# A decoder layer's expert sum on eight cores: three halved rows at the end, a table load moved, two matmuls for the convolution's statistics

## The chip, the cores and the metric

The kernel runs on all 8 cores of one Trainium2 chip. Each core computes 64 of the 512 positions, with no exchange between them. The metric is the device time of the slowest core in microseconds, the median of several runs.

## The reference

One layer for 512 positions (16 learned meta tokens stand ahead of them), width 1024, all in float32:

```
hn = RMSNorm(h);  p = hn @ W_in -> c_q | c_kv | k_rope | B | C | u
attn = latent attention(c_q, c_kv, k_rope), 8 heads, causal
conv = B * causal depthwise convolution of 3 taps (C * u)
h = h + W_out(concat(RMSNorm(attn), RMSNorm(conv)))
h = h + PEER(RMSNorm(h));  y = RMSNorm(h)
```

PEER: eight heads each score 128 + 128 keys, take the 16 best of either side, of their sums the 16 best, and so choose 16 of 16384 experts. With x the normed position, u[e] and v[e] the expert's two vectors of 1024 and g the softmax of the 16 sums, the head adds the sum over e of g[e] * gelu(u[e] . x) * v[e].

## The kernel before

**The front.** x and w_first come in eight parts. ScalarE squares a part of x, VectorE multiplies x by the gain and adds the squares into `total` (lines 880 to 887), TensorE multiplies. The positions' sums of squares are then matmuls of `total` with a column of ones (lines 375 to 384): four blocks of 128 positions, the last 16 positions twice, the core's own 64 positions twice for the column `VAR_OWN`, and for the column `VAR_HALO` the own 64 positions once more and twice the 32 from the halo's start. `stats_done` lets VectorE form the variances (line 890 on), ScalarE their roots, VectorE the inverses. ScalarE scales c_q into `cqn`, loads the exponential's table with a call on a single element (`bring_table(ACT.Exp)`, line 694), copies the turned c_q into `cqT` once `cq_turned` is reached, and then copies q through `q_nope`, `q_nopeT` and `q_parts`. TensorE meanwhile projects q (it needs w_uq and `cqT`), makes scores, and fits the convolution's gates (`conv_cu`, `conv_b`) between. Every weight load is issued by SyncE in one order written out by hand; it holds back `w_out_att` and what follows until `q_done`, and the last three parts of w_query until `gates_done` is 2.

**The experts.** A core has 64 positions and 8 heads, so 128 partitions hold 64 positions of two heads, and there are 4 pairs of heads with 16 experts each: 64 rows. A row is one indirect transfer issued by GpSimd (line 828): for each partition the 8 KB of one expert, u in the first half and v in the second, 1.05 MB in all, into one of 14 slots of `ring`. From row 14 on an issue waits until the row 14 before it has been added (`v_added`).

Rows are worked on in groups (`GROUPS`): seven of eight, and then, before the change, (56..59), (60, 61) and (62, 63). For each group:
- VectorE makes a dot product of u with x for each row as it lands (`dot_rows`, line 1122); behind the last one of the group it signals `part_dotted`.
- ScalarE takes the gelu of the group (`gelu_of`), VectorE multiplies by the gate (`weigh`, line 1130), ScalarE makes a diagonal matrix of each row's 64 weights (`diag_of`; six slots).
- TensorE multiplies v by the diagonal and adds into PSUM (`add_rows`, by the helper of line 347): two halves of 512 columns, on two halves of the array at once, each as two matmuls. `v_added` counts rows.
- VectorE and ScalarE meanwhile search the experts of the next pairs (groups 0 to 2).

TensorE has after the last but one group a filler, `keep_warm(HALF_D)`: a matmul of 512 columns whose result nobody reads.

**The tail.** The last `TAIL` rows come in two halves: first the u halves of all of them (line 838, h = 0), then the v halves of all but the last, and last the v half of the last row in two quarters of 2 KB for each partition (line 845). An issue of a u half waits for its slot as a whole row does. After the last row ScalarE squares and sums the result, a matmul adds the two halves, and root, inverse, scaling and the store of 256 KB follow.

Of the kernel before, what the change touches and what calls it, by code (L numbers as in the profile page):

```python
# [22 lines left out]
TOK = T // CORES  # L23
HALO = 2
OWN = TOK + HALO
QUAD = 32
# [28 lines left out]
VAR_X, VAR_OWN, VAR_HALO, VAR_C, VAR_Q = 0, KTILES, KTILES + 1, KTILES + 2, 2 * KTILES + 2  # L55
NVAR = VAR_Q + 1

PART = 8
PARTS = TOPK // PART
ROWS = PAIRS * TOPK  # L60
SLOTS = 14
TAIL = 2
WSLOTS = 6

V_G1, V_GQ, V_GKV, V_GA, V_GC, V_G2 = 0, 8, 10, 11, 15, 19
# [5 lines left out]


GROUPS = [(a, a + PART) for a in range(0, ROWS - PART, PART)]
GROUPS += [(ROWS - PART, ROWS - 4), (ROWS - 4, ROWS - TAIL), (ROWS - TAIL, ROWS)]


def row_at(n):
# [15 lines left out]
def build_program(nc):  # L93
    f32, f32r, u32 = mybir.dt.float32, mybir.dt.float32r, mybir.dt.uint32
    ALU, ACT, AX = mybir.AluOpType, mybir.ActivationFunctionType, mybir.AxisListType
# [17 lines left out]
    with ctx:  # L113

        def sb(stack, name, shape, dt=f32):
            return stack.enter_context(nc.sbuf_tensor(name, shape, dt))
# [5 lines left out]
        iota, ones = small[:, V_IOTA:V_IOTA + 128], small[:, V_ONE:V_ONE + 1]  # L122
# [23 lines left out]
        expert = sb(ctx, "expert", [128, PAIRS, TOPK], u32)  # L146
        half_row = sb(ctx, "half_row", [128, 2, TAIL], u32)
        quarter_row = sb(ctx, "quarter_row", [128, 2], u32)
# [20 lines left out]
        front = ExitStack()  # L169
# [12 lines left out]
        total = sb(norming, "total", [128, XPAD])  # L182
# [15 lines left out]
        o_lat = sb(front, "o_lat", [128, HEADS * TOK])  # L198
        taps = sb(front, "taps", [128, 2, 4, TOK])
        first_taps = sb(front, "first_taps", [128, CONV_W + 2, 4, HALO])  # L200
        mixed = sb(front, "mixed", [128, 4, TOK])
        mixed_sq = sb(front, "mixed_sq", [128, 2, 4, TOK])
        mixed_g = sb(front, "mixed_g", [128, 2, 4, TOK])
# [19 lines left out]
        def bank(i, half):  # L223
            return Q[i][:, 512 * half:512 * half + 512]
# [15 lines left out]
        def sem(name):  # L240
            return ctx.enter_context(nc.semaphore(name))
# [15 lines left out]
        sq_added, final_spread, final_ready = sem("sq_added"), sem("final_spread"), sem("final_ready")  # L257
        constants_set, pads_set, sq_ready, x_ready, total_ready = (
            sem("constants_set"), sem("pads_set"), sem("sq_ready"), sem("x_ready"), sem("total_ready"))
        cq_done, stats_done, kv_done = sem("cq_done"), sem("stats_done"), sem("kv_done")  # L260
        cq_squared, kv_squared, var_ready, root_ready, inv_ready = (
            sem("cq_squared"), sem("kv_squared"), sem("var_ready"), sem("root_ready"), sem("inv_ready"))
        cqn_ready, cq_turned, cqT_ready, q_done, q_copied, q_rotated = (
# [78 lines left out]
        def _(pe):  # L342
# [3 lines left out]
            def mm(out, lhsT, rhs, start, stop):  # L346
                return nc.tensor.matmul(out, lhsT, rhs, start=start, stop=stop)  # L347
# [10 lines left out]
            for k in range(KD):  # L358
                pe.wait_ge(x_ready, k + 1)
                pe.wait_ge(wfirst_loaded[k], 16)  # L360
                for narrow in (k % 2 == 1, k % 2 == 0):
                    if narrow:
                        last = mm(bank(1, 0)[0:TOK, 0:QL], x[:, k, HALO:OWN], w_first[:, k, 0:QL], k == 0, k == KD - 1)
# [4 lines left out]
                    for t in range(KTILES - 1):  # L368
                        to = bank(0, t // 3)[:, (t % 3) * (KVL + ROPE):(t % 3 + 1) * (KVL + ROPE)]
                        last = mm(to, x[:, k, 128 * t:128 * (t + 1)], w_first[:, k, QL:], k == 0 and t % 3 == 0, k == KD - 1 and t >= 2)  # L370
# [6 lines left out]
                mm(bank(1, 1)[:, t:t + 1], total[:, 128 * t:128 * (t + 1)], ones, True, True)  # L377
            for a in (0, TOK):
                mm(bank(1, 1)[a:a + TOK, KTILES - 1:KTILES], total[:, T:XPAD], ones, True, True)
                mm(bank(1, 1)[a:a + TOK, VAR_OWN:VAR_OWN + 1], total[:, HALO:OWN], ones, True, True)  # L380
            mm(bank(1, 1)[0:TOK, VAR_HALO:VAR_HALO + 1], total[:, HALO:OWN], ones, True, True)
            for a in (TOK, TOK + QUAD):
                last = mm(bank(1, 1)[a:a + QUAD, VAR_HALO:VAR_HALO + 1], total[:, 0:QUAD], ones, True, True)
            last.then_inc(stats_done, 1)

            def conv_cu(ks):
# [30 lines left out]
            for j in range(2):  # L417
                last = nc.tensor.transpose(bank(3, 1)[:, TOK * j:TOK * (j + 1)], cqn[:, 128 * j:128 * (j + 1)], ident[0:TOK, 0:TOK])
# [4 lines left out]
            for t in range(4):  # L423
                last = nc.tensor.transpose(bank(1, 0)[:, 128 * t:128 * (t + 1)], c_nat[:, t, :], ident)
# [6 lines left out]
            for k in range(2):  # L431
                mm(bank(2, 0)[0:TOK, :], cqT[:, k, :], w_uq[:, k, 0:HEADS * NOPE], k == 0, k == 1)
                last = mm(bank(2, 1)[TOK:, 0:HEADS * ROPE], cqT[:, k, :], w_uq[:, k, HEADS * NOPE:], k == 0, k == 1)
# [11 lines left out]
            for j in range(4):  # L445
                last = nc.tensor.transpose(bank(3, 1)[:, TOK * j:TOK * (j + 1)], q_nope[:, 128 * j:128 * (j + 1)], ident[0:TOK, 0:TOK])
# [7 lines left out]
            for i in range(PAIRS):  # L454
                last = mm(bank(2, 0)[:, 128 * i:128 * (i + 1)], w_uk[:, i, :], q_nopeT[:, i].rearrange("p a t -> p (a t)"), True, True)
# [3 lines left out]
            for h in range(HEADS):  # L459
                last = nc.tensor.transpose(bank(2, 1)[:, TOK * h:TOK * (h + 1)], parts_of(q_parts[TOK:, h]), ident[TOK:, TOK:])  # L460
# [78 lines left out]
            for h in range(HEADS):  # L539
                a = 64 * (h % 2)  # L540
                last = mm(bank(0, 0)[a:a + 64, TOK * (h // 2):TOK * (h // 2 + 1)], w_uv[:, VDIM * h:VDIM * (h + 1)],
                          o_lat[:, TOK * h:TOK * (h + 1)], True, True)
# [78 lines left out]
            for k in range(KD):  # L621
                for a in (0, TOK):
                    last = mm(Q[0][a:a + TOK, 128 * k:128 * (k + 1)], hT[:, k, :], ident, True, True)
            last.then_inc(x2_done, 1)
            for half in range(2):
                a = 64 * half
# [38 lines left out]
        def _(sc):  # L665
# [3 lines left out]
            def bring_table(f):  # L669

                act(table[:, :], eps[:, :], f)
# [19 lines left out]
            act(root[:, :], var[:, :], ACT.Sqrt).then_inc(root_ready, 1)  # L691
            sc.wait_ge(inv_ready, 1)
            act(cqn[:, :], bank(1, 0)[0:TOK, 0:QL], ACT.Copy, scale=inv[0:TOK, VAR_Q:VAR_Q + 1]).then_inc(cqn_ready, 1)
            bring_table(ACT.Exp)
            sc.wait_ge(gains_loaded, 16)
            sc.wait_ge(cq_turned, 1)
            for j in range(2):
                last = act(cqT[:, j, :], bank(3, 1)[:, TOK * j:TOK * (j + 1)], ACT.Copy, scale=small[:, V_GQ + j:V_GQ + j + 1])
# [6 lines left out]
            for a in range(2):  # L705
                rows = slice(NOPE * a, NOPE * (a + 1))
                last = act(q_nopeT[rows, :, a, :], bank(3, 1)[rows, 0:PAIRS * TOK].rearrange("p (i t) -> p i t", t=TOK), ACT.Copy)
            last.then_inc(q_nopeT_ready, 1)
            sc.wait_ge(q_rope_ready, 1)
            act(q_parts[TOK:, :, 0], q_rot[TOK:, 2].unsqueeze(2).broadcast_to([TOK, HEADS, 2, ROPE]), ACT.Copy).then_inc(q_high_ready, 1)  # L710

# [137 lines left out]
        def _(dve):  # L849
            steps = [0]  # L850
            V = nc.vector
# [27 lines left out]
            for k in range(KD):  # L879
                dve.wait_ge(sq_ready, k + 1)  # L880
                V.tensor_scalar(x[:, k, 0:L], x[:, k, 0:L], vec(V_G1, k), None, ALU.mult).then_inc(x_ready, 1)  # L881
                if k:
# [3 lines left out]
                    last = V.tensor_tensor(total[:, 0:L], sq[:, 0] if k == 1 else total[:, 0:L], sq[:, k % 2], ALU.add)  # L886
                    last.then_inc(sq_added if k < KD - 1 else total_ready, 1)


            dve.wait_ge(stats_done, 1)  # L890
            chain(V.tensor_scalar(var[:, 0:VAR_C], bank(1, 1)[:, 0:VAR_C], 1.0 / D, EPS, ALU.mult, ALU.add))
            chain(V.tensor_scalar(eps_var[:, :], var[:, 0:KTILES + 1], EPS, None, ALU.mult))
# [12 lines left out]
            for p, a, b, src in raw_keys:  # L905
                src = src[p, 0:(KVL + ROPE) * (b - a)].rearrange("p (t f) -> p t f", f=KVL + ROPE)[:, :, 0:KVL]
                last = V.tensor_tensor(c_nat[p, a:b], src, inv[p, VAR_C + a:VAR_C + b].unsqueeze(2).broadcast_to(list(src.shape)), ALU.mult)
            last.then_inc(c_ready, 1)
            for p, a, b, src in raw_keys:
                src = src[p, 0:(KVL + ROPE) * (b - a)].rearrange("p (t f) -> p t f", f=KVL + ROPE)[:, :, KVL:]  # L910
                last = V.tensor_tensor(k_rot[p, 0, a:b], src, inv[p, VAR_X + a:VAR_X + b].unsqueeze(2).broadcast_to(list(src.shape)), ALU.mult)
# [69 lines left out]
            for j in range(4):  # L981
                last = V.tensor_scalar(taps[:, 0, j, HALO:], zT[:, j, HALO:TOK], vec(V_CW, j), vec(V_CB, j), ALU.mult, ALU.add)
            chain(last)
            for n in range(1, CONV_W):
                for j in range(4):
                    last = V.scalar_tensor_tensor(taps[:, n % 2, j, HALO:], zT[:, j, n + HALO:n + TOK], vec(V_CW, 4 * n + j),
                                                  taps[:, (n - 1) % 2, j, HALO:], ALU.mult, ALU.add)
# [10 lines left out]
            for n in range(CONV_W):  # L998
                last = V.tensor_tensor(first_taps[:, n], zT[:, :, n:n + HALO], over_halo(V_CW + 4 * n), ALU.mult)
# [231 lines left out]
```

## Time and profile before

| | us |
|---|---|
| median of 3 runs (lowest, highest) | 293.29 (293.23, 293.8) |
| the profiled execution, in all | 293.99 |
| its span on the slowest core, core 1 | 292.2 |
| spans of the 8 cores | 289.6 to 292.2 |
| TensorE busy | 178.5 (61%) |
| VectorE busy | 154.1 (53%) |
| ScalarE busy | 67.6 (23%) |
| GpSimd busy | 63.8 (22%) |

The profile is of one execution, on its slowest core. PE is TensorE's matmuls, PEld its weight loads, DVE VectorE, ACT ScalarE, POOL GpSimd and SP SyncE; L347 is a line of the kernel, here the helper that makes most matmuls, and L667 the one that makes all of ScalarE's instructions. `out<-in` names the buffers. Busy time of TensorE is modelled from starts. A time in brackets behind an instruction is how long its engine stood still before it, and after the arrow what ended that.

### The profile page before, as it was taken

What the parts mean: (1) busy time and instruction counts of PE and PEld (TensorE: products, weight loads), DVE (VectorE), ACT (ScalarE), POOL (GpSimd) and SP (SyncE); (2) the same over time, 40 slices, a digit from 0 to 9 for tenths busy, and PEclk for the clock granted to TensorE, in tenths of its full rate; (3) what the DMA queues carried; (4) which work ended last, traced back from release to release, by engine and by line L of the source; (5) the groups of instructions that cost most, each with busy time, mean ns of one, the idle gap of its engine ahead of it and who ended that gap; (6) DMA issues with size and microseconds to landing.
All of it is one profiled execution on the core that took longest, in us unless ns stands there. A gap on an engine that the chain in (4) does not pass through costs nothing.

```text
span 292.2 us, 2953 instructions; the slowest of 8 cores (289.6 to 292.2 us)
## 1 busy us (share of the span) xinstructions
PE 178.5 (61%) x994; PEld 85.2 (29%) x994; DVE 154.1 (53%) x465; ACT 67.6 (23%) x174; POOL 63.8 (22%) x73
## 2 busy tenths in 40 slices
PE   7999999999932207952982760292085038009684
PEld 3785545657620102530261210120021012002121
DVE  3546656352844338946974894533433443353451
ACT  2336236312300203043005520200030030003114
POOL 0000000000476002700540270064027007204100
PEclk9999999999975555885687585566558559755889
DMA  6999999999999999999999999999999999999960
GB/s 132 303 302 308 335 330 317 333 327 325 320 334 330 326 345 321 329 342 334 340 331 334 336 339 330 339 343 341 330 332 331 335 338 340 334 338 336 325 223 38
DMA packets 15811, 92.22 MB, mean 316 GB/s; under 512 B 2098, under 2 KB 3378, under 8 KB 7092
## 3 DMA queue, kind: packets, MB, share of 16 engines
q0 software_dynamic: 9520, 67.11, 68.0%
q1 hardware_dynamic: 6276, 24.92, 27.1%
q8 instruction: 8, 0.13, 0.2%
q14 instruction: 7, 0.06, 0.1%
HBM read 91.77 MB, written 0.26 MB: 315 GB/s over the span
## 4 chain that ended last, share of the span: by engine, by line
DMA 51%; PE 34%; DVE 5%; ACT 3%; POOL 3%; issue 2%; DVEq 0%
DMA ring<-experts,expert 51%; PE Q L347 32%; DVE ring L1122 3%; POOL ring L828 3%; ACT w_diag L667 1%; PE Q L486 1%; ACT acts L667 1%; DVE weight L1130 1%; PE Q L411 0%; DVE topi L1050 0%; PE Q L562 0%; ACT junk L667 0%; ACT L667 0%; PE Q L460 0%; PE Q L439 0%
## 5 line engine op out<-in xcount | busy, mean ns | idle before, releaser
L347 PE MATMUL Q<-ring,w_diag 128*64 128x512 f32 x256 | 79.5, 788 | 91.9 <-ACT w_diag L667 91.9
L1122 DVE CUSTOM_DVE_ANT_0 ring<-ring,Q 128x1024 f32<-128x1024 f32 x64 | 77.2, 1220 | 89.0 <-DMA ring<-experts,expert 84.8
L828 POOL DMA_INDIRECT ring<-experts,expert x62 | 58.5, 943 | 190.7 <-PE Q L347 105.6
L347 PEld LDWEIGHTS Q<-ring,w_diag 128*64 128x64 f32 x256 | 22.3, 179 | 146.6 <-ACT w_diag L667 111.9
L347 PE MATMUL Q<-wq,hT 128*64 128x128 f32 x256 | 21.3, 295 | 11.9 <-issue 11.9
L667 ACT ACTIVATE acts<-dots,ss 128x8 f32<-128x8 f32 (+2 forms) x10 | 3.0, 299 | 106.7 <-DVEq L1125 106.7
L667 ACT ACTIVATE w_diag<-small_t,weight 128x64 f32<-128x64 f32 x64 | 17.9, 338 | 18.8 <-PE Q L347 15.6
L347 PEld LDWEIGHTS Q<-wq,hT 128*64 128x64 f32 x256 | 16.9, 147 | 16.5 <-issue 16.5
L347 PE MATMUL Q<-w_conv,x 128*32 128x512 f32 (+1 forms) x96 | 16.6, 600 | 0.0
L667 ACT ACT_TABLE_LOAD x12 | 15.4, 1283 | 0.9 <-PEq L1226 0.7
L347 PE MATMUL Q<-w_first_t,x 128*128 128x160 f32 (+2 forms) x96 | 14.1, 324 | 0.0
L347 PEld LDWEIGHTS Q<-w_first_t,x 128*128 128x128 f32 (+1 forms) x96 | 10.9, 171 | 3.6 <-issue 2.7
L667 ACT ACTIVATE q_sb<-Q,ss 128x128 f32<-128x128 f32 x8 | 2.9, 367 | 38.4 <-remote 30.3
L881 DVE TENSOR_SCALAR x<-x,small_t 128x528 f32<-128x528 f32 x8 | 4.0, 495 | 8.2 <-ACT sq L667 8.2
L667 ACT ACTIVATE sq<-x 128x528 f32<-128x528 f32 x8 | 5.1, 643 | 11.1 <-DMA x<-x_cols 8.7
L347 PE MATMUL Q<-junk 128*128 128x512 f32 x8 | 5.9, 911 | 1.5 <-DVE junk L863 1.5
L347 PEld LDWEIGHTS Q<-w_conv,x 128*32 128x32 f32 (+1 forms) x96 | 4.9, 118 | 6.0 <-issue 3.7
L838 POOL DMA_INDIRECT ring<-experts,half_row x3 | 2.8, 936 | 16.3 <-PE Q L347 16.1
L1122 DVE DVE_READ_ACCUMULATOR2_ANT dots<- 128x1 f32 x64 | 5.3, 83 | 0.0
L594 PE MATMUL Q<-small_t,q_sb 128*128 128x128 f32 x8 | 2.9, 365 | 3.4 <-issue 1.8
L667 ACT ACTIVATE probs<-shifted,row_neg 128x528 f32<-128x528 f32 x4 | 2.9, 735 | 7.6 <-DVE row_neg L959 7.6
L347 PE MATMUL Q<-cT,q_lat 128*128 128x264 f32 x16 | 4.4, 399 | 0.0
(200 smaller groups left out, 180.6 us busy)
## 6 DMA issues: line engine op xcount, KB each, us to landing
wq<-w_query SPq DMA_DIRECT2D x4, 2048.0 KB, 24.0
w_conv<-w_conv SPq DMA_DIRECT2D x12, 512.0 KB, 16.1
x<-x_cols SPq DMA_DIRECT2D x8, 264.0 KB, 7.5
w_out_conv<-w_out SPq DMA_DIRECT2D x1, 2048.0 KB, 24.3
w_out_att<-w_out SPq DMA_DIRECT2D x1, 2048.0 KB, 28.5
w_first_t<-w_first SPq DMA_DIRECT2D x8, 208.0 KB, 7.6
ring<-experts,expert POOLq DMA_INDIRECT x62
w_uq_t<-w_uq SPq DMA_DIRECT2D x1, 768.0 KB, 11.7
```

The costliest lines, as they stand in the source:

```text
L347: return nc.tensor.matmul(out, lhsT, rhs, start=start, stop=stop)
L486: nc.tensor.transpose(bank(2, 0)[:, 128 * t:128 * (t + 1)], probs[:, i % 2, 128 * t:128 * (t + 1)], ident)
L594: nc.tensor.transpose(turned_query(side), q_sb[:, side, :], ident).then_inc(query_turned, 1)
L667: return nc.scalar.activation(to, src, f, **kw)
L828: nc.gpsimd.indirect_dma_start(ring[:, n % SLOTS, :], None, experts_d, bass.IndirectOffsetOnAxis(ap=expert[:, p, j:j + 1], axis=0)).then_i ...
L838: nc.gpsimd.indirect_dma_start(ring[:, n % SLOTS, D * h:D * (h + 1)], None, halves_d, bass.IndirectOffsetOnAxis(ap=half_row[:, h, i:i + 1] ...
L881: V.tensor_scalar(x[:, k, 0:L], x[:, k, 0:L], vec(V_G1, k), None, ALU.mult).then_inc(x_ready, 1)
L1122: V.tensor_tensor_reduce(out=ring[:, i % SLOTS, 0:D], in0=ring[:, i % SLOTS, 0:D], in1=Q[0][:, :], scale=1.0, scalar=0.0, op0=ALU.mult, op ...
L1130: V.scalar_tensor_tensor(weight[:, p, part], acts[:, p, part], gate_inv[:, p:p + 1], gate[:, p, part], ALU.mult, ALU.mult).then_inc(weight ...
```

## The change

`TAIL` becomes 3, and the last eight rows form two groups, (56..60) and (61..63), where there were three. The u halves of rows 61 to 63 come first, then the v halves of 61 and 62, then the two quarters of 63. The filler follows the group (56..60), which is now the last but one.

ScalarE's call that loads the exponential's table moves from behind `cqn` to behind `q_nopeT`, ahead of `q_parts`.

VectorE copies the own 64 columns of `total` twice side by side, and the own 64 and twice the 32 of the halo side by side, into `arranged`; two matmuls of 128 columns then give the columns `VAR_OWN` and `VAR_HALO`, in place of five narrower ones. TensorE waits for the copies with a new semaphore.

```diff
-TAIL = 2
+TAIL = 3
...
-GROUPS += [(ROWS - PART, ROWS - 4), (ROWS - 4, ROWS - TAIL), (ROWS - TAIL, ROWS)]
+GROUPS += [(ROWS - PART, ROWS - TAIL), (ROWS - TAIL, ROWS)]
...
+        arranged = sb(front, "arranged", [128, 2, 128])
...
                 mm(bank(1, 1)[a:a + TOK, KTILES - 1:KTILES], total[:, T:XPAD], ones, True, True)
-                mm(bank(1, 1)[a:a + TOK, VAR_OWN:VAR_OWN + 1], total[:, HALO:OWN], ones, True, True)
-            mm(bank(1, 1)[0:TOK, VAR_HALO:VAR_HALO + 1], total[:, HALO:OWN], ones, True, True)
-            for a in (TOK, TOK + QUAD):
-                last = mm(bank(1, 1)[a:a + QUAD, VAR_HALO:VAR_HALO + 1], total[:, 0:QUAD], ones, True, True)
+            pe.wait_ge(total_arranged, 1)
+            for n in range(2):
+                last = mm(bank(1, 1)[:, VAR_OWN + n:VAR_OWN + n + 1], arranged[:, n, :], ones, True, True)
             last.then_inc(stats_done, 1)
...
             act(cqn[:, :], bank(1, 0)[0:TOK, 0:QL], ACT.Copy, scale=inv[0:TOK, VAR_Q:VAR_Q + 1]).then_inc(cqn_ready, 1)
-            bring_table(ACT.Exp)
             sc.wait_ge(gains_loaded, 16)
...
             last.then_inc(q_nopeT_ready, 1)
+            bring_table(ACT.Exp)
             sc.wait_ge(q_rope_ready, 1)
...
+            dve.wait_ge(total_ready, 1)
+            own_total = total[:, HALO:OWN]
+            V.tensor_copy(arranged[:, 0, :].rearrange("p (a t) -> p a t", a=2), own_total.unsqueeze(1).broadcast_to([128, 2, TOK]))
+            V.tensor_copy(arranged[:, 1, 0:TOK], own_total)
+            V.tensor_copy(arranged[:, 1, TOK:].rearrange("p (a t) -> p a t", a=2),
+                          total[:, 0:QUAD].unsqueeze(1).broadcast_to([128, 2, QUAD])).then_inc(total_arranged, 1)
             dve.wait_ge(stats_done, 1)
```

## Rows read from the trace of the kernel before

**Rows 1.** The page: busy share of the transfer engines in 40 slices, in tenths

```profile
DMA  6999999999999999999999999999999999999960
```

**Rows 2.** Windows: stretch, its length, busy us (instructions) by engine, clock, DMA share, GB/s

```profile
30.00:80.00 50.00, 49.75 (x400) 29.57 (x400) 27.42 (x107) 16.95 (x37) 2.83 (x3) 1.00 1.00 326
80.00:280.00 200.00, 94.53 (x418) 36.18 (x416) 105.48 (x301) 33.52 (x96) 60.34 (x65) 0.65 0.99 334
```

**Rows 3.** The chain of waits near its end: start us, us, what

```profile
280.35 1.22 DVE ring L1122
...
282.66 4.88 PE Q L347 x18
```

**Rows 4.** Timeline of the tail: start us, us, engine, line, operation, buffers, count

```profile
273.77 1.22 DVE L1122 CUSTOM_DVE_ANT_0 ring<-ring,Q 128x1024 f32<-128x1024 f32 x1 [1.79 <-DMA ring<-experts,expert]
...
276.08 5.12 PE L347 MATMUL Q<-ring,w_diag 128*64 128x512 f32 x16 [2.90 <-ACT w_diag L667]
276.86 1.22 DVE L1122 CUSTOM_DVE_ANT_0 ring<-ring,Q 128x1024 f32<-128x1024 f32 x1 [1.21 <-DMA ring<-experts,expert]
...
282.14 1.21 DVE L1122 CUSTOM_DVE_ANT_0 ring<-ring,Q 128x1024 f32<-128x1024 f32 x1
...
283.28 1.22 DVE L1122 CUSTOM_DVE_ANT_0 ring<-ring,Q 128x1024 f32<-128x1024 f32 x1
...
284.52 1.12 PE L347 MATMUL Q<-final_gain_rows,small_t 128*128 128x512 f32 x2
...
285.58 1.94 PE L347 MATMUL Q<-ring,w_diag 128*64 128x512 f32 x8
...
286.06 0.14 PEld L347 LDWEIGHTS Q<-ring,w_diag 128*64 128x64 f32 x2 [0.29 <-ACT w_diag L667]
286.49 0.14 PEld L347 LDWEIGHTS Q<-ring,w_diag 128*64 128x64 f32 x2 [0.29 <-issue]
```

**Rows 5.** Windows by granted clock (columns as in rows 2), in three bursts and the tail

```profile
218.30:223.40 5.10, 5.10 (x20) 1.29 (x16) 1.52 (x5) 0.00 (x0) 3.65 (x4) 0.81 0.96 320
238.20:241.50 3.30, 3.30 (x8) 0.98 (x10) 1.23 (x2) 1.48 (x6) 0.94 (x1) 0.50 1.01 362
...
263.40:268.80 5.40, 5.38 (x14) 1.69 (x16) 2.46 (x4) 1.86 (x7) 2.08 (x3) 0.50 1.01 335
...
276.00:279.00 3.00, 2.92 (x8) 0.99 (x10) 1.23 (x2) 0.74 (x4) 0.00 (x0) 0.50 0.98 295
```

**Rows 6.** Timeline: TensorE's bursts of eight rows, from 213, 238 and 263 us

```profile
213.01 10.39 PE L347 MATMUL Q<-ring,w_diag 128*64 128x512 f32 x32 [14.25 <-ACT w_diag L667]
...
238.19 8.72 PE L347 MATMUL Q<-ring,w_diag 128*64 128x512 f32 x32 [14.78 <-ACT w_diag L667]
...
263.42 9.75 PE L347 MATMUL Q<-ring,w_diag 128*64 128x512 f32 x32 [16.51 <-ACT w_diag L667]
```

**Rows 7.** By tile: the two quarters of the last row, issue and landing

```profile
L845 POOL DMA_INDIRECT ring<-experts,quarter_row x2: 951/951/951, 269.8 to 271.0; - x2
...
DMA to landing us min/median/max: 14.8/15.1/15.3
```

**Rows 8.** Timeline of the front, in parts

```profile
18.96 0.70 DVE L886 TENSOR_TENSOR total<-total,sq 128x528 f32<-128x528 f32 x1
...
21.25 1.55 PE L347 MATMUL Q<-small_t,total 128*128 128x1 f32 x22
...
24.51 1.28 ACT L667 ACT_TABLE_LOAD   x1
...
26.49 0.66 PEld L347 LDWEIGHTS Q<-w_uq_t,cqT 128*64 128x64 f32 x7 [0.93 <-DMA w_uq_t<-w_uq]
...
30.51 0.29 DVE L934 TENSOR_SCALAR mask<-small_t,limit_t 128x128 f32<-128x128 f32 x1 [0.74 <-DMA limit_t<-limit]
...
31.46 0.63 ACT L667 ACTIVATE q_parts<-q_rot 64x512 fp32r<-64x512 f32 x1
...
34.51 0.71 PE L460 MATMUL Q<-small_t,q_parts 64*128 64x64 f32 x8
```

More of the change, by code:

```diff
@@ L259, in build_program @@
             sem("constants_set"), sem("pads_set"), sem("sq_ready"), sem("x_ready"), sem("total_ready"))
-        cq_done, stats_done, kv_done = sem("cq_done"), sem("stats_done"), sem("kv_done")
+        total_arranged, cq_done, stats_done, kv_done = sem("total_arranged"), sem("cq_done"), sem("stats_done"), sem("kv_done")
         cq_squared, kv_squared, var_ready, root_ready, inv_ready = (
```

## The prediction

> **What bounds the kernel now.** I read the page first, for the transfer engines. They are busy at nine tenths or more in every slice from the second to the 38th [rows 1]. The windows make it exact: from 30 to 80 us the share is 1.00 at 326 GB/s, from 80 to 280 us it is 0.99 at 334 GB/s [rows 2]. TensorE is also full in the first of these (49.75 of 50 us), but half empty in the second. So the time is the time to bring the bytes, plus what is left to do once the last rows are there; work that ends earlier in the front only waits longer for bytes.
>
> Then the end of the chain of waits: the dot product of row 61 at 280.35 us, which a transfer lets go, and from 282.66 us one unbroken run of 18 matmuls, 4.88 us long [rows 3]. After TensorE's last matmul at 287.52 us come square, root, scaling and the store, 4.7 us to the end of the span; the change leaves them alone.
>
> The timeline of the tail is what the rest stands on [rows 4]. Each 1.22 us custom VectorE instruction is the dot product of one row, and it starts when the row's first half is there. Rows 59, 60, 61, 62, 63 start at 273.77, 276.86, 280.35, 282.14 and 283.28 us. The group 56 to 59 was added by TensorE from 276.08 us, that is 2.31 us after the start of its last dot (rest of the dot, gelu, weight, first diagonal); the last group started 285.58 − 283.28 = 2.30 us after its own. I use 2.30 us. Rows 60 and 61 were added from 282.66 us, then the two filler matmuls of 512 columns ran at 284.52 us, and rows 62 and 63 at 285.58 us, ending at 287.52 us. So the filler takes 1.06 us of TensorE's queue and two rows 1.94 us. Their weight loads at 286.06 and 286.49 us show the pace: a pair of matmuls each 0.43 us, two pairs a row, so 0.86 us a row and 1.94 − 1.72 = 0.22 us for the last one's end, at a granted clock of 1.00 (2.4 GHz).
>
> **Edit 1: three halved rows and the groups (56..60), (61..63).** The bytes are the same. Before, row 61 landed whole ahead of the halves of 62 and 63; now the first halves of 61, 62 and 63 land ahead of the second halves of 61 and 62 and the two quarters of 63. The first half of 63 now has the place in the stream that the first half of 62 had, which was there by 282.14 us. The last dot can start at about 282.1 instead of 283.28 us: 1.14 us gained, and this is the whole gain. VectorE is in time for it: dot 60 ends at 278.1 us, its weights come before 279.2 us, and even if the dots of 61 and 62 only followed then, they would be done by 281.6 us.
>
> What it costs lies on TensorE. (a) The last group has three rows instead of two: 0.86 us more behind the last dot. If TensorE were free, the end would be 282.14 + 2.30 + 3 × 0.86 + 0.22 = 287.24 us against 287.52, a gain of 0.3 us. (b) It isn't free. Rows 56 to 59 used to be added from 276.08 us, while row 60 was still on its way; now they wait for dot 60, and the group starts at 276.86 + 2.30 = 279.16 us. From there TensorE has five rows, the filler, which now follows this group, and three rows: eight rows and 1.06 us in one run. At full clock that ends at 279.16 + 8 × 0.86 + 0.22 + 1.06 = 287.32 us. (c) The clock isn't full. TensorE stood still from 273.2 to 276.1 us before the group of four, and was granted 0.50 (1.2 GHz) for its first 3 us; now it stands still from 273.2 to 279.16 us, for 6 us. After longer pauses the same thing shows: the group from 238.19 us ran 3.3 us at 0.50, the one from 263.42 us 5.4 us [rows 5]. Eight rows behind such a pause took 8.72 and 9.75 us as a whole [rows 6], where 8 × 0.86 + 0.22 is 7.10. These two are my ends for the eight rows, and I take their middle, 9.24 us, since where the clock rises within a burst is different each time. The filler comes after the fourth or fifth microsecond and so mostly at full clock: 1.06 us.
>
> TensorE then ends at 279.16 + 9.24 + 1.06 = 289.46 us, between 288.94 and 289.97 us. Against 287.52 that is +1.94 us, from +1.42 to +2.45. The chain would end with a run of matmuls from 279.2 us on, and both the 1.14 us of edit 1 and every transfer vanish behind it: the two quarters of row 63, issued at 269.8 and 271.0 us, landed 15.3 and 14.8 us later, at 285.1 and 285.8 us [rows 7], which is two microseconds before they would be needed.
>
> Row 61 costs one indirect transfer more. POOL issues one each 1.2 us (269.8, 271.0), so its last issue moves from 271.0 to 272.2 us, 13 us ahead of its landing: hidden. If that lead were gone it would cost 1.2 us. For the transfer itself, the two quarters landed 0.7 us apart with 0.26 MB each, some 370 GB/s, no less than the 334 GB/s of whole rows; I take nothing; the bounds are the 0.5 us between the two waits of 14.8 and 15.3 us, as a loss or a gain. The Trainium skill ("DMA: Bandwidth & Descriptors", Rules for kernel authors) speaks against this edit: it wants transfers of a MiB or more, and its table gives 6.15 us for 1 MB alone and 79.0 us for 16 MB. From these figures each further transfer would cost an estimated 1.3 us, and the sum would be 3.2 us instead of 1.94; the landings of this trace, with others queued around them, don't bear it out.
>
> **Edit 2: fewer statistics matmuls.** Eleven calls made 22 matmuls in 1.55 us [rows 8], 0.07 us each. Five calls go and two come, so six matmuls or 0.42 us less. VectorE gets three copies of 128 columns or fewer, between the last sum's end at 19.66 us and the statistics at 21.25 us; a 128-column operation took 0.29 us, so 0.87 us lies in 1.59 us that were idle, and the new wait holds nothing else. If the copies took 0.70 us each, as the 528-column sum does, 0.5 us would come back.
>
> **Edit 3: the exponential's table.** Its load of 1.28 us at 24.51 us stood ahead of cqT. TensorE's weight load at 26.49 us waited for the transfer of w_uq, though, so little of the up to 0.8 us arrives. The load now stands ahead of q_parts (31.46 us), which moves to about 32.9; VectorE's part follows 0.7 us later and takes 0.7 us, against 34.51 us for the turning matmuls behind it: nothing to 0.3 us back. Edits 2 and 3 together bring the front between −1.2 and +0.8 us. At the end of the kernel I cost them at nothing, because the transfer engines are at 1.00 in that stretch and at 0.99 behind it. If that cover were gone, they would count in full.
>
> **The sum.** Against the profiled execution (span 292.2 us, 293.99 us in all, itself 0.7 us above the median of 293.29) the end moves by 1.94 us. I apply it to the median and take 0.1 us off for cores whose last dot waited longest: 293.29 + 1.94 − 0.1, about 295.1 us, or 0.6% slower. A difference under 0.2% (0.59 us) can't be told from none here.
>
> **The rivals.**
> *The clock is full at once* (0.09): TensorE ends at 287.32 us, 0.2 us early, and the time is 293.1 us. For it: the filler exists to hold the clock. Against it: the filler now comes after the pause of 6 us, and a pause of 2.9 us was enough for 0.50.
> *The front's gain arrives* (0.06): edits 2 and 3 start the gathers 1.2 us earlier and the stream ends that much earlier, with the slow run behind it: 293.29 + 1.94 − 1.2 = 294.05 us. Against it is the DMA share of 1.00.
> *Faster* (0.04): the same early stream, and TensorE at full clock from 278.0 us on; 293.29 − 1.2 − 0.2 = 291.9 us. It decides for faster only if row 60's dot starts by 274.3 us under the slow clock (2.55 us earlier), or by about 276.4 us under the full one.
> *The clock is capped in the denser tail* (0.05): from 213.01 us the same eight rows took 10.39 us, with a granted clock of 0.81 in their second half [rows 5, 6]. With 10.39 and 1.06 / 0.81 = 1.31 us the run ends at 290.86 us, +3.3 us: 296.6 us. Against it: the two bursts of eight since then took less, 8.72 and 9.75 us. The Trainium skill ("TensorE: Matmul & The Clock Gate", Seeing it yourself) puts 13/16 of the clock down to three or more cores of a die running dense matmuls; by that rule this rival would be the likelier, as all eight cores add their last rows at about the same time.
> *The forecast* (0.76): +1.4 to +2.5 us.
>
> **How the numbers follow.** The forecast's own ends are 294.6 and 295.8 us. With the front's gain taken in below, and 0.5 us above for transfer losses and for another core being the latest, the range is 293.9 to 296.3 us; it leaves out the two cases below and the capped clock, 0.18. Slower: 0.76 + 0.05 + most of 0.06, 0.85. Same: 0.11. Faster: 0.04.
>
> **What would show it.** Right: the group of five starts 2.3 us behind dot 60, at a granted clock of 0.50; TensorE then runs without a pause through the filler to the last row in about 10.3 us; the last dot starts about 1.1 us earlier, and the diagonals of rows 61 to 63 lie ready before TensorE takes them; dot 60 starts where it did, within 0.5 us. Wrong: a pause between the filler and row 61, a clock of 1.00 from the group's start, or dot 60 earlier by a microsecond, which would say that the front counted.

## The result and the profile after

The changed kernel takes 295.87 us (median of 5 runs, 295.6 to 296.75), the kernel before in the same session 293.80. The ratio is 1.0069 with a 95% interval of 1.0047 to 1.0091: slower by 2.0 us. The forecast was 295.1 us, and +1.84 us against the kernel before. Some executions of every kernel fall into a slower state, some per cent longer with one die's cores at a lower clock, and every ratio and every mean over runs here leaves those out.

The page of the changed kernel, on its slowest core, which is now core 6: the span, and the transfer engines in 40 slices.

```profile
span 293.9 us, 2941 instructions; the slowest of 8 cores (290.9 to 293.9 us)
...
DMA  6999999999999999999999999999999999999940
```

The engines that move the bytes are as full as before [rows 1], and 92.22 MB are moved in both. What grew is what follows them. The chain of waits near its end:

```profile
276.74 1.22 DVE ring L1128
...
279.06 10.22 PE Q L348 x34
289.30 0.70 ACT junk L667 x2
```

Before, the last run of TensorE held 18 matmuls and 4.88 us [rows 3]; now it holds 34 and 10.22 us, and what lets it go is the dot product of row 60, not that of the last row. The timeline of the same stretch, to be laid beside [rows 4]:

```profile
276.74 1.22 DVE L1128 CUSTOM_DVE_ANT_0 ring<-ring,Q 128x1024 f32<-128x1024 f32 x1 [2.30 <-DMA ring<-experts,expert]
...
278.54 1.21 DVE L1128 CUSTOM_DVE_ANT_0 ring<-ring,Q 128x1024 f32<-128x1024 f32 x1
...
279.06 6.41 PE L348 MATMUL Q<-ring,w_diag 128*64 128x512 f32 x20 [7.62 <-ACT w_diag L667]
...
279.68 1.22 DVE L1128 CUSTOM_DVE_ANT_0 ring<-ring,Q 128x1024 f32<-128x1024 f32 x1
...
281.40 1.22 DVE L1128 CUSTOM_DVE_ANT_0 ring<-ring,Q 128x1024 f32<-128x1024 f32 x1 [0.50 <-DMA ring<-experts,half_row]
...
285.40 1.13 PE L348 MATMUL Q<-final_gain_rows,small_t 128*128 128x512 f32 x2
...
286.45 2.80 PE L348 MATMUL Q<-ring,w_diag 128*64 128x512 f32 x12
```

Row 60's dot starts where it did, at 276.7 us on this core (as a mean of the eight cores of each trace 275.1 us, 275.3 before). The group of five follows 2.32 us later. The last dot starts at 281.40 us and its diagonal could be used 2.3 us later, at 283.7; TensorE takes row 61 at 286.45 us, because it is still at the five rows and the filler. The granted clock of that run, by windows (columns as in [rows 2]):

```profile
279.10:282.90 3.80, 3.80 (x10) 1.19 (x12) 3.03 (x6) 1.04 (x5) 0.00 (x0) 0.50 0.80 300
282.90:285.40 2.50, 2.50 (x13) 0.56 (x9) 0.22 (x1) 2.19 (x5) 0.00 (x0) 0.99 0.06 25
285.40:289.20 3.80, 3.80 (x16) 1.07 (x14) 0.00 (x0) 0.23 (x2) 0.00 (x0) 1.00 0.00 0
```

TensorE is busy through all three, and for the first 3.8 us at half clock (1.2 GHz), with ten matmuls where a pair each 0.43 us would have made some eighteen. On all eight cores the 34 matmuls are one run without a pause that starts at 0.50, 9.7 to 11.0 us long, 10.11 us as a mean. In the last window nothing moves: the core has all its bytes and waits for arithmetic.

One number tells the tails of different runs apart without the scatter of the transfers: the end of the last row's matmuls, less the landing of the last quarter, which each core's trace gives. As a mean of the eight cores of one profiled execution:

| kernel | us behind the last landing | ratio to before, interval |
|---|---|---|
| before | 1.72 | |
| changed | 3.32 | 1.0069 (1.0047 to 1.0091) |
| `tail_only` | 3.70 | 1.0072 (1.0044 to 1.0100) |
| `front_only` | 1.70 | 1.0009 (0.9990 to 1.0029) |
| `no_filler` | 2.60 | 1.0030 (1.0017 to 1.0044) |
| `filler_in_pause` | 1.93 | 1.0005 (0.9985 to 1.0026) |
| `filler_in_pause_only` | 1.48 | 0.9976 (0.9952 to 0.9999) |
| `split_four_one` | 1.41 | 1.0040 (1.0019 to 1.0061) |
| `four_halved` | 1.36 | 0.9996 (0.9971 to 1.0022) |
| `four_halved_warm` | 1.19 | 1.0017 (0.9988 to 1.0045) |
| `before_warm` | 1.71 | 1.0027 (1.0001 to 1.0053) |
| `front_late` | 1.77 | 1.0030 (1.0008 to 1.0052) |

The smallest value of any core is 1.12 us, about what the last quarter's own matmuls take (0.43 and 0.65 us). So on average the tail of before had at most 0.6 us to give (1.72 − 1.12).

### The profile page after: what moved, and what is told of

Its sections match the earlier page's. It is cut to its first block, busy times and chain, and to the rows that moved or that the text cites. A ratio compares the mean times of both kernels' runs of the same rounds, so it can differ in the third digit from the quotient of the medians.

```text
span 293.9 us, 2941 instructions; the slowest of 8 cores (290.9 to 293.9 us)
## 1 busy us (share of the span) xinstructions
PE 170.7 (58%) x988; PEld 82.3 (28%) x988; DVE 154.4 (53%) x467; ACT 67.5 (23%) x173; POOL 64.5 (22%) x74
## 2 busy tenths in 40 slices
DMA packets 15955, 92.22 MB, mean 314 GB/s; under 512 B 2114, under 2 KB 3394, under 8 KB 7364
## 4 chain that ended last, share of the span: by engine, by line
DMA 54%; PE 27%; DVE 6%; SPq 4%; ACT 3%; issue 2%; POOL 2%; DVEq 0%; POOLq 0%
DMA ring<-experts,expert 49%; PE Q L348 25%; DMA w_uq_t<-w_uq 5%; DVE ring L1128 3%; POOL ring L828 2%; SPq L301 2%; SPq L304 1%; ACT w_diag L667 1%; PE Q L486 1%; ACT acts L667 1%; DVE weight L1136 1%; ACT L667 0%; SPq L310 0%; PE Q L411 0%; ACT q_nopeT L667 0%
## 5 line engine op out<-in xcount | busy, mean ns | idle before, releaser
L348 PE MATMUL Q<-ring,w_diag 128*64 128x512 f32 x256 | 73.6, 738 | 97.8 <-ACT w_diag L667 97.8
L828 POOL DMA_INDIRECT ring<-experts,expert x61 | 57.3, 940 | 190.7 <-PE Q L348 102.5
L348 PEld LDWEIGHTS Q<-ring,w_diag 128*64 128x64 f32 x256 | 21.3, 170 | 148.1 <-ACT w_diag L667 114.9
L348 PE MATMUL Q<-wq,hT 128*64 128x128 f32 x256 | 17.8, 278 | 7.4 <-issue 7.4
L348 PEld LDWEIGHTS Q<-wq,hT 128*64 128x64 f32 x256 | 14.9, 137 | 10.9 <-issue 10.8
L594 PE MATMUL Q<-small_t,q_sb 128*128 128x128 f32 x8 | 3.2, 401 | 10.2 <-ACT q_sb L667 10.1
L838 POOL DMA_INDIRECT ring<-experts,half_row x5 | 4.7, 935 | 16.1 <-PE Q L348 15.1
L594 PEld LDWEIGHTS Q<-small_t,q_sb 128*128 128x128 f32 x8 | 1.3, 160 | 12.7 <-ACT q_sb L667 11.1
```

The costliest lines, as they stand in the source:

```text
L594: nc.tensor.transpose(turned_query(side), q_sb[:, side, :], ident).then_inc(query_turned, 1)
L828: nc.gpsimd.indirect_dma_start(ring[:, n % SLOTS, :], None, experts_d, bass.IndirectOffsetOnAxis(ap=expert[:, p, j:j + 1], axis=0)).then_i ...
L838: nc.gpsimd.indirect_dma_start(ring[:, n % SLOTS, D * h:D * (h + 1)], None, halves_d, bass.IndirectOffsetOnAxis(ap=half_row[:, h, i:i + 1] ...
```

## The experiments

Each run stood beside the kernel before on the same chip, but three chips were used: one for `tail_only`, `front_only`, `no_filler` and `split_four_one` (the kernel before 293.9 us, a mean over its runs), a second for `filler_in_pause`, `filler_in_pause_only`, `four_halved` and `front_late` (291.2 us), a third for the others (293.9 us). Only ratios to the kernel before are compared, and a +0.9 us here is such a ratio times its time. The second chip has no trace of the kernel before.

**Which edit.** Edit 1 alone, on the kernel before:

```diff
-TAIL = 2
+TAIL = 3
-GROUPS += [(ROWS - PART, ROWS - 4), (ROWS - 4, ROWS - TAIL), (ROWS - TAIL, ROWS)]
+GROUPS += [(ROWS - PART, ROWS - TAIL), (ROWS - TAIL, ROWS)]
```

> Edit 1 alone, on the kernel before. If the whole loss is TensorE's one long run at the end, started cold behind dot 60: ratio 1.0069 as with the full change, within 0.002 (+2.0 us, +1.4 to +2.6). If the front's edits had given back a microsecond that hid part of a larger loss: +3 us or more. If the front's edits were the loss: no difference from the kernel before.

Measured 1.0072: the whole of the loss, +2.1 us. Edits 2 and 3 with the old tail (the same lines of the changed kernel put back):

> Edits 2 and 3 alone, with the groups and halves of before. If the stream of bytes covers the front: 0.0 us, within 0.5, and row 59's dot starts no earlier than before. If the front's gain arrives: up to -1.2 us. If the front's edits are the loss: +2 us.

Measured 1.0009, +0.3 us with an interval of −0.3 to +0.8: no part of the loss that can be told from nothing.

**What in the tail: queue or clock.** The filler behind the group of five taken out:

```diff
                 if n < 2:
                     search(n + 2)
-                if n == len(GROUPS) - 2:
-                    keep_warm(HALF_D)
```

> The full change without the two filler matmuls behind the group of five. Theory (one run of TensorE sets the end): 1.06 us less than the changed kernel, so +0.9 us against the kernel before. Rival (a late diagonal or a late transfer holds row 61): no difference from the changed kernel, and a pause of TensorE ahead of row 61.

1.0030, +0.9 us, as expected, and 1.1 us less than the changed kernel. On the slowest core all 32 matmuls of the eight rows are one piece, 9.99 us long because the clock stayed at 0.50 for more than half of it. As a mean of the eight cores the run is 9.43 us instead of 10.11, and 10.46 in `tail_only`: 0.7 to 1.0 us less for a filler of 1.06 us, as where the clock rises scatters from trace to trace.

```profile
279.39 9.99 PE L348 MATMUL Q<-ring,w_diag 128*64 128x512 f32 x32 [6.43 <-ACT w_diag L665]
```

Then the clock. Fillers went into the pause ahead of the group of five; the second run has them and not the old one.

```diff
+                if n == len(GROUPS) - 3:
+                    for _ in range(5):
+                        keep_warm(HALF_D)
                 if n == len(GROUPS) - 2:
                     keep_warm(HALF_D)
```

> The full change with five more filler matmuls of 512 columns right behind the group 48 to 55, so that TensorE's pause ahead of row 56 shrinks from about 6 us to about 1 us. Theory (a cold clock is 2.1 of the microseconds): the group of five starts at a granted clock of 1.00, the run from row 56 to row 63 takes about 8.1 us instead of 10.2, and the time is back to that of the kernel before, -0.2 us (-0.6 to +0.3). Rival (the clock is not what matters, the queueing behind dot 60 is): within 0.5 us of the changed kernel.

1.0005: the loss is gone with every row, dot and transfer where the change has put it, and with five fillers more. (One filler is one call, two matmuls in the trace.) The timeline and a window of core 0, where the pause shrank to 1.6 us:

```profile
275.92 4.51 PE L348 MATMUL Q<-ring,w_diag 128*64 128x512 f32 x20 [1.60 <-ACT w_diag L670]
280.37 1.13 PE L348 MATMUL Q<-final_gain_rows,small_t 128*128 128x512 f32 x2
281.42 2.79 PE L348 MATMUL Q<-ring,w_diag 128*64 128x512 f32 x12
```

```profile
275.90:280.00 4.10, 4.08 (x20) 1.35 (x20) 3.25 (x7) 1.23 (x5) 0.00 (x0) 1.00 0.96 332
```

Five rows take 4.51 us at a granted clock of 1.00 instead of 6.41, and the whole run 8.3 us instead of 10.2. On core 2 the fillers were through 2.8 us ahead of the group, the clock fell all the same, and the five rows took 6.21 us, and core 5 went the same way after 2.6 us; those two cores end 2.5 and 3.3 us behind their last landing, the others 1.4 to 1.8. So one execution has both cases side by side: the same order of work, with a warm clock on six cores and a cold one on two.

> As the run with fillers in the pause, but without the one behind the group of five. TensorE is then no longer the bound: rows 56 to 60 end at about 4.3 us behind their start, and row 61 waits for its diagonal. Theory: the end is set by the last dot, three rows behind it, -0.3 us against the kernel before (-0.7 to +0.2), so no more than 0.2 us better than with both fillers. Rival (TensorE still sets the end): a full 1.06 us better than with both fillers.

0.9976, −0.7 us, with an interval that just leaves out 1. It is 0.29% or 0.8 us below the run with both fillers, and the intervals of the two overlap: it lies between the 0.2 us that the last dot's bound allows and the full 1.06 us, nearer to the second. TensorE still set the end on some cores, most plainly on two where the clock was not full: 2.43 us behind the last landing on core 2, 2.13 us on core 6, 1.1 to 1.3 on the others. A window of core 2, from 274 us:

```profile
274.00:278.00 4.00, 4.00 (x14) 1.28 (x14) 3.57 (x8) 1.60 (x6) 0.00 (x0) 0.81 0.97 321
```

Core 2 ran at a granted clock of 0.81 from 265 to 283 us, a third level beside 0.50 and 1.00, and core 3 did too (and ended 1.3 us behind its landing). Core 6 was another case: the same window shows 0.81 there as well, but as the mean of 1.00 (274 to 276 us) and 0.50 (277 to 279 us), behind a pause of 2.56 us. A window's mean is a level only if shorter windows inside it show the same.

**The old split with three halved rows.** The changed kernel with the group of five taken apart again:

```diff
-GROUPS += [(ROWS - PART, ROWS - TAIL), (ROWS - TAIL, ROWS)]
+GROUPS += [(ROWS - PART, ROWS - 4), (ROWS - 4, ROWS - TAIL), (ROWS - TAIL, ROWS)]
```

> The full change with the groups of before, (56..59), (60), (61..63) counted from its halves. TensorE starts on rows 56 to 59 one row earlier, at half clock, and has them and the filler behind it before the last dot. Theory (the lost overlap is the cause): against the kernel before -0.3 us (0 to -0.6), against the changed kernel -2.3 us. Rival (three halved rows cost transfer time, or the third row behind the last dot costs more than 0.86 us): against the kernel before +1 us or more.

This missed: 1.0040, +1.2 us, where −0.3 was expected, though seven of the eight profiled cores end 1.1 to 1.5 us behind their last landing, better than before. The eighth, core 0, ends 2.85 us behind it. Its timeline and windows:

```profile
272.97 4.51 PE L348 MATMUL Q<-ring,w_diag 128*64 128x512 f32 x20 [3.38 <-ACT w_diag L667]
...
277.42 1.12 PE L348 MATMUL Q<-final_gain_rows,small_t 128*128 128x512 f32 x2
...
281.71 4.49 PE L348 MATMUL Q<-ring,w_diag 128*64 128x512 f32 x12 [3.17 <-ACT w_diag L667]
```

```profile
278.60:281.70 3.10, 0.00 (x0) 0.00 (x0) 1.67 (x5) 0.69 (x3) 0.00 (x0) 1.00 0.78 299
281.71:285.20 3.49, 3.49 (x10) 1.05 (x12) 0.00 (x0) 1.91 (x4) 0.00 (x0) 0.51 0.05 21
```

TensorE is through with row 60 and the filler early, stands still for 3.17 us, and the three rows behind the last dot then run at half clock: 4.49 us instead of 2.80. The pause's length alone does not decide it: on the same core a pause of 3.38 us came ahead of rows 56 to 60, and those ran at full clock, 4.51 us for five. The metric is the slowest of eight cores, and one such core can set it. The spans of all timed runs fit that: the mean over the cores is 290.93 us against 290.87 for the kernel before, but the mean of the slowest core 292.88 against 292.05. Yet this trace does not show the loss. Core 0's bytes had landed first of all, so it ended at 290.9 us, ahead of cores 1 and 6 at 291.1, and this execution took 292.95 us, less than the kernel before does. That cold cores make the 1.2 us is a guess that the spans allow; the cause stays open.

**Four halved rows, and warm variants.** `TAIL = 4` in the changed kernel, so that the groups are (56..59) and (60..63):

> The full change with four halved rows, groups (56..59) and (60..63). TensorE adds rows 56 to 59 one row earlier, and the last first-half lands another half row (about 1.3 us) earlier, for 0.86 us of one more row behind it. Theory: -0.6 us against the kernel before (-1.2 to 0), unless the landing of the last quarter takes over as the bound, which would show as a pause of TensorE ahead of row 63. Rival (each halved row costs transfer time of its own): +1 us or more.

0.9996: no difference. The mean behind the last landing is 1.36 us, but on one core, core 5, the clock fell in the last group behind a pause of 3.19 us (2.67 us), and on cores 0 and 1 the tail ran at 0.81 (1.3 us). The mean span over cores and runs is 288.09 against 287.99 us, so what the traced cores saved behind the landing did not shorten the average core. With the front of before and fillers in both pauses:

```diff
-                if n == len(GROUPS) - 2:
-                    keep_warm(HALF_D)
+                if n == len(GROUPS) - 3:
+                    for _ in range(2):
+                        keep_warm(HALF_D)
+                if n == len(GROUPS) - 2:
+                    for _ in range(3):
+                        keep_warm(HALF_D)
```

> The kernel before with four halved rows, groups (56..59) and (60..63), two fillers behind the group 48 to 55 and three behind 56 to 59; the front as before. Theory: the last group is ready 2.3 us behind the last first-half, TensorE is warm and free then, and the end lies 0.5 us before that of the kernel before (-1.0 to 0.0): ratio 0.998. If the three fillers run at half clock on some cores and so cover the last group's start: 0 to +1 us.

1.0017 (0.9988 to 1.0045): no difference, where 0.998 was expected. All cores end 1.1 to 1.5 us behind their last landing, as good as it gets, and still the time is not better; the mean span over cores and runs is 290.81 against 290.78 us. If the other executions have such tails too, the 0.5 us won behind the landing is lost ahead of it. The traces alone can't show that: their last landing is at 285.04 us as a mean of the cores, 284.51 in the kernel before, but the other traces from the first and third chip scatter from 284.26 to 284.98. And two fillers alone, in the kernel before:

```diff
+                if n == len(GROUPS) - 4:
+                    for _ in range(2):
+                        keep_warm(HALF_D)
                 if n == len(GROUPS) - 2:
                     keep_warm(HALF_D)
```

> The kernel before with two filler matmuls of 512 columns behind the group 48 to 55, so that rows 56 to 59 start at full clock. Theory: in the kernel before TensorE is not what the end waits for (rows 60 and 61 and the filler are through when the last diagonals come), so a warm clock earlier brings nothing: 0.0 us, within 0.5, against -1.8 us for fillers in the pause of the changed kernel. Rival (a warm clock is worth the same in any tail): -1 us or more.

1.0027, so no gain. Two fillers made the group 56 to 59 run at full clock (3.65 us) on four of the eight traced cores only, where the kernel before has one; on those four too the tail ends 1.5 to 1.9 us behind the landing. So a warm clock won nothing where TensorE is not behind. The interval, 1.0001 to 1.0053, even says slower, by 0.8 us. On core 6 rows 56 to 59 ran at full clock and were through early, and the clock had fallen when rows 60 and 61 came:

```profile
274.00:278.00 4.00, 3.65 (x16) 1.06 (x16) 1.23 (x2) 0.98 (x4) 0.00 (x0) 1.00 0.98 291
280.50:283.60 3.10, 3.06 (x8) 0.77 (x8) 1.93 (x3) 0.23 (x1) 0.00 (x0) 0.50 0.61 237
```

That core ends 1.90 us behind its landing against 1.74 before, too little for 0.8 us; the rest stays open.

**The front.** With traces of both kernels in hand, the front of the changed kernel turned out later, not earlier: as a mean of the eight cores the first gather is issued at 76.76 us instead of 75.71. Each edit alone, one profiled execution each:

> Edit 3 alone, on the kernel before; one look at the front's own times, as a mean of the eight cores. The change's trace has cqT 0.4 us earlier, but q_parts 1.5 us later and the scores, the gates and the first gather about 1.0 us later. If the table's load ahead of q_parts is the cause: q_parts 33.3 us instead of 31.8, first row maximum 38.7 instead of 37.6, first gather 76.8 instead of 75.7. If the statistics' matmuls are the cause: all of them as before, or earlier.

> Edit 2 alone, on the kernel before; one look. If the table's load is the cause of the later front: q_parts at 31.8 us or up to 0.4 us earlier, and the first gather at 75.7 us or earlier. If the new copies and matmuls are the cause: the first gather at about 76.8 us.

The means over the cores:

| us | before | changed | `table_only` | `stats_only` |
|---|---|---|---|---|
| first statistics matmul to first variance | 1.59 | 1.73 | 1.59 | 1.73 |
| from there to q_parts | 8.66 | 9.79 | 9.85 | 8.62 |
| first row maximum at | 37.64 | 38.70 | 38.54 | 37.81 |
| first gather at | 75.71 | 76.76 | 76.60 | 75.87 |

It is mostly the table: alone it moves the row maximum and the gather by 0.9 us of the 1.05. The statistics' 0.14 us are most of the rest; that first line is the same within 0.01 us on all eight cores, though the later marks of kernels with the same front scatter by as much (`tail_only` has its first gather at 75.85 us). Core 1 of the changed kernel, front:

```profile
31.87 1.28 ACT L667 ACT_TABLE_LOAD   x1
33.38 0.63 ACT L667 ACTIVATE q_parts<-q_rot 64x512 fp32r<-64x512 f32 x1
34.12 0.69 DVE L948 TENSOR_TENSOR q_parts<-q_rot,q_parts 64x512 fp32r<-64x512 f32 x1 [3.24 <-ACT q_parts L667]
...
34.84 0.69 DVE L951 CAST k_ropeT<-Q 128x512 fp32r<-128x512 f32 x1
34.86 0.57 PEld L460 LDWEIGHTS Q<-small_t,q_parts 64*128 64x128 f32 x8 [0.89 <-DVE q_parts L948]
...
36.44 0.69 DVE L956 CAST q_ropeT<-Q 128x512 fp32r<-128x512 f32 x1
```

and two of these on the same core of the kernel before:

```profile
32.91 0.69 DVE L945 CAST k_ropeT<-Q 128x512 fp32r<-128x512 f32 x1
...
35.33 0.69 DVE L950 CAST q_ropeT<-Q 128x512 fp32r<-128x512 f32 x1 [0.86 <-PE Q L460]
```

Ahead of cqT the load had mostly been hidden behind w_uq's transfer: from the first variance to TensorE's first load of cqT it is 3.28 us in `table_only` against 3.67, so 0.4 us came back there. Ahead of q_parts nothing hides it. VectorE stands still for 3.24 us, and then does its half of q_parts first and its copies of k and a piece of the mask behind it. Before, it had done those by 34.5 us, ahead of the turning of q; now they begin at 34.84 us, so the cast of the turned q, which waited for TensorE before, waits for VectorE's own queue and comes 1.1 us later. Every score, gate and gather behind it moves by the same 1.0 to 1.1 us.

The statistics gained nothing. Eleven calls took 1.59 us, eight take 1.73:

```profile
22.06 1.16 PE L348 MATMUL Q<-small_t,total 128*128 128x1 f32 x12
...
23.15 0.61 PE L348 MATMUL Q<-small_t,arranged 128*128 128x1 f32 x4
```

A matmul of this kind has 0.10 us here, not the 0.07 us that I had by dividing 1.55 by 22. In the kernel before the eight with 128 weight columns start 0.11 us apart and the fourteen with 64 or 32 columns 0.04 us apart. So ten of the cheap ones went and four of the dear ones came.

Why does a front that is 1.0 us late cost so little? The kernel before with three matmuls more on TensorE ahead of the statistics:

```diff
             pe.wait_ge(matrices_made, 1)
             pe.wait_ge(total_ready, 1)
+            for _ in range(3):
+                mm(bank(3, 1), ident, x[:, 0, 0:512], True, True)
```

> The kernel before with three more matmuls of 512 columns (whose result nobody reads) on TensorE's queue ahead of the statistics, 3.2 us at a point that everything in the front waits for. Theory (the transfer engines cover the front, by more than the change could move it): within 0.5 us of the kernel before. Rival (the front counts in full): +3.2 us; a third of it or so would say that the cover is thin.

1.0030, +0.9 us: neither nothing nor 3.2. The first gather came at 77.37 us. The changed front had it at 76.36 us on this chip and at 76.76 on the other, so the kernel before would be near 75.3 here, and the delay near 2.1 us: an estimate by which a third of the 3.2 us was absorbed on the way. Of the rest 0.9 us counted, with an interval from 0.2 to 1.5 us; the mean span over cores and runs rose by 1.4 us. Core 3 at the stretch in which the weights end and the gathers take over, before and with the delay (last three columns: clock, DMA share, GB/s):

```profile
78.00:84.00 6.00, 4.41 (x57) 3.21 (x56) 5.47 (x32) 1.88 (x2) 4.41 (x5) 1.00 0.98 325
```

```profile
78.00:84.00 6.00, 5.86 (x74) 3.96 (x70) 5.44 (x35) 1.88 (x2) 3.99 (x5) 1.00 0.85 296
```

The share falls from 0.98 to 0.85 there, 0.8 us of transfer time in six. But core 3 has the largest fall of the eight: as a mean over the cores the share goes from 0.965 to 0.93, which is 0.2 us, and the two traces are from different chips. So this stretch is one place where a late front comes through, and where the rest of the loss passes is not shown. The cover that the prediction took from two long windows is thinner than their 1.00 and 0.99 say. No run tried an earlier front; a share of 0.98 in that stretch leaves it little.

## Why the prediction was right, and where it was not

**The end was sized right.** The group of five starts 2.32 us behind dot 60 (2.30 said), the run of TensorE takes 10.22 us (10.30 said), eight rows of it 9.16 (9.24 said), and it ends at 289.28 us (289.46 said). The start at a clock of 0.50, the run without a pause and the diagonals that lie ready are all there. The experiments bear out both terms: without the filler the loss is 0.9 us (1.0030), with a warm start on most cores it is gone (1.0005). The two do not add up to the loss, as each is taken from the same run that has to catch up with the last dot. The last landing was said to be 2 us ahead of need; the last quarter landed at 285.5 us, 2.7 us ahead of its matmuls. How close the 9.24 us came is partly luck: it is the middle of two bursts, and the eight cores of the changed kernel have 8.6 to 9.9 us for the eight rows.

**The gain of edit 1 was under-sized, without effect.** The last dot was to start 1.14 us earlier. Counted from dot 60, it starts 5.1 us later instead of 6.7 as a mean of the cores, so 1.6 us earlier. The prediction took 282.14 us, the start of dot 62, for the landing of that row's first half; [rows 4] show no wait for a transfer ahead of that dot, so the half had been there before. All of it vanishes behind TensorE's run, as said.

**The loss is edit 1's alone**, as said: 1.0072 by itself.

**The step that failed is edit 3's**: "nothing to 0.3 us back" from the load ahead of q_parts. The front came 1.05 us later, 0.9 us of it by this edit alone. I had compared the new time of VectorE's half of q_parts with the start of the turning matmuls and had not followed what stands behind that half on VectorE's own queue, nor that q_lat follows q_parts on ScalarE. Edit 2's 0.42 us were an average over unlike matmuls; measured, it is 0.14 us the other way. The band that I gave for both together, −1.2 to +0.8 us, missed +1.05 at its upper end. Nothing that can be told from none reached the time (`front_only`, −0.3 to +0.8 us), because the transfers cover that stretch. That part of the argument held only nearly: `front_late` shows that of 3.2 us a quarter or more comes through.

**The rivals.** A full clock at once was made by hand, on six of eight cores, and its +0.15 us (−0.4 to +0.8) holds the −0.2 that it was priced at. A capped clock did not come in the changed kernel: from row 56 on all eight cores have 0.50 and then 1.00. Nor does a denser tail bring it. Through the tail 0.81 stood on cores 2 and 3 of `filler_in_pause_only`, on cores 0 and 1 of `four_halved`, and on cores 2 and 3 of `front_late`, whose tail is that of the kernel before; `filler_in_pause`, with the most matmuls in its tail, had it on no core. All four are from the second chip, and no other trace has it there. Wherever it stood, early or late, it stood on both cores of a pair (0 and 1, 2 and 3, 4 and 5, 6 and 7): in the kernel before on 0, 1, 6 and 7 at 220 us, with 1.00 on the four others. The Trainium skill's limiter ("TensorE: Matmul & The Clock Gate", Seeing it yourself) takes a whole die to 13/16 once three of its cores run dense matmuls. These traces differ from it: with all eight cores adding, two cores of a die are at 0.81 and two at 1.00, and the changed tail has it on none. What sets it was not tried.

The Trainium skill's rule on transfers of a MiB or more ("DMA: Bandwidth & Descriptors", Rules for kernel authors) would by the prediction's estimate have asked for 1.3 us more for the halved row; `tail_only` loses 2.1 us, and its arithmetic ends 2.0 us further behind the last landing (3.70 us against 1.72), so there is no such term, and the change's last quarters, issued at 270.3 and 271.5 us, landed as fast as before [rows 7]:

```profile
L845 POOL DMA_INDIRECT ring<-experts,quarter_row x2: 951/952/954, 270.3 to 271.5; - x2
...
DMA to landing us min/median/max: 14.0/14.3/14.6
```

## What to carry to other kernels

In a tail, work that is ready early should be done early even in small groups: joining two groups saves a signal and moves the start of everything to the last member's landing, here 3 us of TensorE's time. The tails show this (1.41 us behind the landing with the group taken apart, 3.32 joined); the times of those two kernels, 1.0040 and 1.0069, have overlapping intervals. After a pause, price matmuls at the half clock by a burst of the same trace that follows a like pause. Look at every core: after pauses of two to four us some cores of one execution are cold and others warm, and where the slowest of eight counts, the profiled one is not enough. When an instruction is moved from a covered place, follow the queues of all engines behind its new place, not only the next reader.

## What the runs showed of the hardware

- The pauses of 5.5 to 7.6 us ahead of the group of five, on all eight cores of the changed kernel, `tail_only` and `no_filler`, were each followed by a granted clock of 0.50. Shorter ones went either way. On core 0 of `split_four_one` a pause of 3.38 us was followed by five rows in 4.51 us at full clock, and the next, of 3.17 us, by three rows in 4.49 us at half clock instead of 2.80. Pauses of 1.6 us (`filler_in_pause`, core 0) and 1.0 us (`split_four_one`, core 4) cost nothing.
- The level of 0.81 stood on pairs of neighbouring cores, in the kernel before on 0, 1, 6 and 7 at 220 us while the others of both dies had 1.00.
- Filler matmuls are not free where they seem to be: two of them in an idle stretch of the kernel before went with +0.27% (0.01% to 0.53%), and only a part of that was found in the trace.
- Halving four rows and warming TensorE brings the end of the arithmetic to within 1.1 to 1.5 us of the last landing on all traced cores, yet the time stays. That the stream of bytes then ends about 0.5 us later follows from the spans only if the untraced executions have the same tails; neither that nor a cause is shown.
